# Moving x copies, conv-gate weights, exps and first loads in a hybrid decoder layer

## What was changed

Four things move. At the start the first weights wait for the first constants, and the loads of x stand differently between the weights. The copies of x to `out` go from one place behind the q projections to one copy in each pass of the GLU loop, behind the group's shuffles. The load of the second conv-gate chunk is issued one group later and waits for the last shuffle. The eight exps of an attention unit go from one tick behind a GLU group into that group, four behind the GLU value's eviction and four behind the Tanh. Beside these, the rope of q that runs on VectorE does its plain copy on VectorE and no longer on ScalarE.

```diff
-        def wload(src, col0):
+        def wload(src, col0, R=()):
...
-            cx.dma('pool', WBUF[i].ap, wv(src, col0, 512), s_wb[i], W=[WBUF[i]])
+            cx.dma('pool', WBUF[i].ap, wv(src, col0, 512), s_wb[i], R=R, W=[WBUF[i]])
...
-                     8, s * 8 + j, r1, r2, [f], [b_], *(('pool', 'pool') if E == 'pool' else ()))
+                     8, s * 8 + j, r1, r2, [f], [b_], E, 'pool' if E == 'pool' else 'dve')
...
                 for i in range(4):
-                    cx.dma('pool', wq0[i // 2][i % 2].ap, wv(w_in, 256 * (i // 2), 256, 8 * (i % 2), 8), s_wq[i], W=[wq0[i // 2][i % 2]])
+                    cx.dma('pool', wq0[i // 2][i % 2].ap, wv(w_in, 256 * (i // 2), 256, 8 * (i % 2), 8), s_wq[i],
+                           R=[cpa], W=[wq0[i // 2][i % 2]])
                 p1_load(0, order[1], 1, bufs, R=[wq0[0][0]])
                 cx.dma('sp', bq.ap, bqkv_d[:, 0:1024], s_bqkv, R=[wq0[0][1]], W=[bq])
-                p1_load(0, order[2], 2, bufs, R=[wq0[1][0]])
-                p1_load(0, order[3], 3, bufs, R=[wq0[1][1]])
+                p1_load(0, order[2], 2, bufs)
+                p1_load(0, order[3], 3, bufs, R=[wq0[1][0]])
+                p1_load(0, order[4], 4, bufs, R=[wq0[1][1]])
                 cx.dma('sp', cpb_.ap, cpack_d[:, NCA:NCP], s_c3, W=[cpb_])
-                p1_load(0, order[4], 4, bufs)
...
-            for j in range(NJ if s + 1 < NSUP else NJ - 1):
-                cx.dma('sp', out_d[row0 + j * 128:row0 + (j + 1) * 128, :], x_ext[row0 + HALO + j * 128:row0 + HALO + (j + 1) * 128, :],
-                       s_cp, R=[mix_t[7][7]], W=[out_t[s * NJ + j]], group=True)
...
             def glu_group(c, gi):
+                ue = 2 * c + gi // 2 if gi != 1 else None
...
+                if ue is not None:
+                    att_e(ue, 0)
                 bg = nbank()
...
+                if ue is not None:
+                    att_e(ue, 1)
...
-            def att_e(ui):
+            def att_e(ui, part):
...
-                for h in range(8):
+                for h in range(4 * part, 4 * part + 4):
...
+                if part == 0:
+                    return
...
-                for lag_, f in ((5, att_o), (4, att_t), (2, att_n), (1, att_e), (0, att_s)):
+                for lag_, f in ((5, att_o), (4, att_t), (2, att_n), (0, att_s)):
...
                 conv_shuffle(c)
+                if c < (NJ if s + 1 < NSUP else NJ - 1):
+                    r0 = row0 + c * 128
+                    cx.dma('sp', out_d[r0:r0 + 128, :], x_ext[r0 + HALO:r0 + HALO + 128, :], s_cp, W=[out_t[s * NJ + c]],
+                           group=True)
                 tick()
-            wgc[1] = wload(w_in, 4864)
...
             gconv(0)
             tick()
+            wgc[1] = wload(w_in, 4864, R=[rs])
             gconv(1)
```

## What the kernel has to compute

```python
def reference(x, ...):              # x (1, 16384, 2048) float32
    h = rms_norm(x, pre_norm_g)
    p = h @ w_in + b_in             # 2048 -> 5376
    q, k, v, g_attn, glu_val, glu_gate, g_conv = split(p, ...)
    q = partial_rope(q); k = partial_rope(k)       # 16 q heads, 2 kv heads of 64
    attn = sliding_window_attention(q, k, v, sinks) * silu(g_attn)  # window 128, blocks of 128
    # conformer_conv: GLU -> causal depthwise conv of 31 -> LayerNorm -> silu -> pointwise
    conv = conformer_conv(glu_val, glu_gate, ...) * silu(g_conv)
    y = concat([attn, conv]) @ w_out + b_out
    return x + rms_norm(y, post_norm_g)
```

## Baseline

| | before |
|---|---|
| median of 3 runs | 1165.51 us |
| profiled execution, its time | 1172.88 us |
| its span, slowest core (6) | 1171.3 us |
| TensorE busy (matmuls) | 1062.5 us, 91% |
| VectorE / ScalarE / GpSimd busy | 532.6 / 424.8 / 216.6 us |
| DMA queue of GpSimd, of SyncE | 80.74 MB, 60.04 MB |
| the chain that ended last: TensorE / DMA / SyncE's queue / ScalarE | 71% / 13% / 5% / 5% |

### One profiled run, no edit

One profiled execution on the slowest core, in us unless ns is written; L12 is line 12 of the kernel. 1 busy time (PEld: TensorE's weight loads), 2 busy tenths in 40 slices (PEclk: granted clock), 3 DMA queues, 4 the chain that ended last, 5 costly groups with the idle time before them and its releaser, 6 DMA issues.

```text
span 1171.3 us, 17836 instructions; the slowest of 8 cores (1146.7 to 1171.3 us)
## 1 busy us (share of the span) xinstructions
PE 1062.5 (91%) x6848; PEld 552.7 (47%) x6906; DVE 532.6 (45%) x897; ACT 424.8 (36%) x1037; POOL 216.6 (18%) x215
## 2 busy tenths in 40 slices
PE   3799999689999979999999999778999988999997
PEld 1556444345555434445544644344565543444443
DVE  3654200257576419336645540025767733742434
ACT  2532211255555526115512322135556542601111
POOL 0450000024345410000001000002444532000000
PEclk9888888799999989999999999899999998999999
DMA  9683399714644456987699509871453453992535
GB/s 204 232 128 52 69 154 158 124 39 99 104 92 86 96 146 116 167 221 184 140 152 165 102 7 173 152 136 41 99 119 84 101 127 96 173 181 44 104 72 108
DMA packets 26534, 141.93 MB, mean 121 GB/s; under 512 B 5985, under 2 KB 6369, under 8 KB 15969
## 3 DMA queue, kind: packets, MB, share of 16 engines
q0 software_dynamic: 8784, 80.74, 42.7%
q1 hardware_dynamic: 17666, 60.04, 19.2%
HBM read 171.72 MB, written 32.51 MB: 174 GB/s over the span
## 4 chain that ended last, share of the span: by engine, by line
PE 71%; DMA 13%; SPq 5%; ACT 5%; DVE 3%; issue 3%; POOL 0%; ACTq 0%; DVEq 0%; POOLq 0%
PE psum L1135 18%; PE psum L819 8%; DMA arena<-w_in 7%; PE psum L1015 7%; PE psum L827 7%; DMA arena<-arena 5%; PE psum L777 5%; PE psum L635 5%; SPq L152 5%; PE psum L1104 4%; PE psum L866 4%; PE psum L631 4%; PE psum L593 2%; ACT arena L925 2%; PE psum L530 2%
## 5 line engine op out<-in xcount | busy, mean ns | idle before, releaser
L1135 PE MATMUL psum<-arena 128*128 128x512 bf16 x939 | 207.2, 379 | 1.1
L1135 PEld LDWEIGHTS psum<-arena 128*128 128x128 bf16 x960 | 93.6, 98 | 111.4
L819 PE MATMUL psum<-arena 128*128 128x352 bf16 (+1 forms) x768 | 127.5, 321 | 16.1 <-DMA arena<-w_in 12.6
L777 PE MATMUL psum<-arena 128*128 128x512 bf16 x502 | 124.0, 412 | 9.6 <-DMA arena<-w_in 8.9
L827 PE MATMUL psum<-arena 128*128 128x352 bf16 (+1 forms) x768 | 120.7, 310 | 0.0
L1015 PE MATMUL psum<-arena 128*128 128x512 bf16 x500 | 110.9, 379 | 5.3 <-ACT arena L1019 3.0
L819 PEld LDWEIGHTS psum<-arena 128*128 128x128 bf16 x768 | 73.8, 101 | 66.7 <-issue 29.3
L925 ACT ACTIVATE arena<-psum,arena 128x128 f32<-128x128 f32 x256 | 93.9, 367 | 21.5 <-DVE arena L915 0.8
L904 DVE COPY_PREDICATED psum<-arena,psum 128x1024 f32<-128x1024 uint16 x32 | 38.7, 1210 | 138.4 <-PE psum L898 138.4
L827 PEld LDWEIGHTS psum<-arena 128*128 128x128 bf16 x768 | 75.1, 98 | 37.7
L777 PEld LDWEIGHTS psum<-arena 128*128 128x128 bf16 x512 | 53.2, 104 | 79.4 <-issue 50.6
(11 more groups left out here) (128 smaller groups left out, 1348.2 us busy)
## 6 DMA issues: line engine op xcount, KB each, us to landing
arena<-w_in POOLq DMA_DIRECT2D x12, 2048.0 KB, 22.4
arena<-x_ext SPq DMA_DIRECT2D x18, 1024.0 KB, 9.3
arena<-w_in POOLq DMA_DIRECT2D x16, 1024.0 KB, 10.2
out<-arena POOLq DMA_DIRECT2D x15, 1024.0 KB, 8.8
arena<-w_out POOLq DMA_DIRECT2D x6, 2048.0 KB, 20.8
arena<-arena SPq DMA_DIRECT2D x64, 66.0 KB, 2.0
arena<-arena SPq DMA_DIRECT2D x64, 65.9 KB, 2.0
arena<-arena SPq DMA_DIRECT2D x64, 65.9 KB, 2.0
```

Of the source, the lines that this page charges most:

```text
L777: cx.op('pe', lambda e, k=k, b=b, c0=c0, c=c: e.matmul(out=bank[b], lhsT=wga[c // 4].ap[:, k, (c % 4) * 128:(c % 4 + 1) * 128], rhs=xv[:, ...
L819: cx.op('pe', lambda e, k=k: e.matmul(out=bank[bv][:, 0:n], lhsT=wbuf.ap[:, k, o:o + 128], rhs=xv[:, k, st:st + n], start=(k == 0), stop=( ...
L1135: cx.op('pe', lambda e, k=k: e.matmul(out=bank[b], lhsT=MIX.ap[:, k, j * 128:(j + 1) * 128], rhs=wo[n][k][0].ap[:, wo[n][k][1], :], start= ...
```

## Timing with the edit

New time over old: 0.949, so faster.

The changed kernel takes 1104.00 us, the median of four runs (1102.79 to 1108.99), against 1164.39 us before, now the median of four: a ratio of 0.949 with a 95% interval of 0.945 to 0.953, by which some 59 us (55 to 64) were gained. Some executions run some per cent slower, with the cores of a die at a lower clock wherever it was recorded; every ratio here leaves these out, the 1222.55 us of before among them. The forecast was 1138 us.

A forecast was written before the change was run, and what follows sets the result against it. TensorE was taken to bound the kernel, idle about 109 of 1171 us. 18 - 5 + 11 + 5 + 2 = 31 us, of which 27 kept: 1165.5 - 27 = 1138 us, range 1120 to 1162.

The forecast's parts named there:

- the copies' term: Copies of x moved from behind the q projections into the GLU loop: 18 us returned, 5 us charged.
- The held load's term: Last shuffles of each superblock no longer collide with the 2 MB conv-gate load: 11 of 15.4 us of taps' waits return.
- Copies: 18 of 21.5 us of weight waits return: At the attention gate and GLU, TensorE waits 8.9 and 12.6 us for weights; 18 of these 21.5 us return.
- Copies: 5 us charged for contention in the loop: In the GLU loop, where the DMA share is 0.50, the moved copies' contention costs 5 us.
- Exps: 5 us of the scores' waits return: Attention scores wait 8.4 us for exps; four exps now run under the gate matmuls, so 5 us return.
- Start: 2 us: First transposes wait 19.1 us for normalised tiles; an undisturbed first x tile gains, held weights lose: 2 us net.
- rope: 0: The copy in the later ropes moves from ScalarE to VectorE, left at 0.
- Clock: 4 of 31 us taken off: Clock fell to 0.81 in the copy stretch; a busier TensorE may be granted less elsewhere, so 27 of 31 us kept.
- The way to slower: Copies in the loop delay each following shuffle; 16 taps stages wait 2 to 3 us more, about 40 us, giving 1178 us.

## Looking back

### Why the gain was twice the forecast

The step that failed is the size of the copies' term: the forecast gave 13 us for moving them out of the burst, and they measured 32. It was right that the burst delays weight loads; it left out the slow matmuls behind each wait and charged for contention that the runs hardly show. The held load's term was too small in the same way, 11 us against 19.

The main cause: in the old place the copies of x ran as a burst of 8 (then 7) transfers of 1 MB beside three 2 MB weight loads, which then landed in 37.5 us instead of 16.3 (medians, core 2), longer than the 27.8 us of half an attention gate that should hide them. TensorE waited 25.8 us for weights as the mean of the eight cores, and ran the matmuls behind such a wait at the lower clock level, which the return of the burst puts at 6.0 us of busy time. With the copies alone put back the kernel was 31.8 us slower; with the copies alone moved, the old kernel was 32.2 us faster, over half of the whole gain of 59 us. The load of the second conv-gate chunk, put back alone, cost 18.7 us and the exps 9.1 us. The three sum to 59.6 us and so to the whole of 59; each is uncertain by about 5 us, and as all three are differences to the same runs, what they leave for the start and the rope is nothing, give or take some 10 us.

Step by step:

- *Copies: 18 of 21.5 us of weight waits return.* The mechanism was right, the term too small. The 21.5 us were read on core 6, which was the slowest for its clock; cores 0 to 5 waited 26 to 30 us. All of it returned, not 18: no wait for weights is left on any core after.
- *Copies: 5 us charged for contention in the loop.* Too much, as far as the runs resolve it. With the copies left out altogether the time fell by 1 us, with an uncertainty of 5, and the waits for shuffles by 1.6 us, from 3.8 to 2.2. One copy in each pass of 22 to 24 us lands in 9.0 us (median, core 2) where a DMA share of 0.50 left room; in the burst the median was 44.6 us. Together the copies were put at 18 - 5 = 13 us and measured 32.
- *Held load: 11 us.* The collision of the 2 MB load with the last shuffles was read rightly from the longest wait, and undoing the hold alone brought back 12.4 us of shuffle waits. It cost 18.7 us, as the taps behind a late shuffle also took longer (64 of them 5.43 instead of 3.65 us), 4.0 us in all. The slack was there as forecast: no wait for the held load appeared.
- *Exps: 5 us of the scores' waits return.* With the exps put back alone, waits grew by about as much (4.1 us), but the kernel took 9.1 us longer: TensorE was also busy 6.0 us longer, 3.7 of them in the scores' matmuls and 1.8 in the GLU value's. Why is open, and with an uncertainty of 5 us some of the time may be chance.
- *Start: 2 us; rope: 0.* No gain is seen: the first matmul of the attention gate, behind the start and the q projections, begins at 128.3 us before and after (mean of cores 0 to 5), though the wait of the first transposes went from 19.5 to 18.5 us. Neither part was undone by itself.
- *Clock: 4 of 31 us taken off because a busier TensorE may be granted less.* The sign was wrong: the mean granted clock rose, from 0.967 to 0.971 on cores 0 to 5 before to 0.987 to 0.993 on all cores after. The 0.81 in the copy stretch was that of cores 6 and 7 alone, and was there from 60 us on, ahead of the copies; cores 0 to 5 show another thing. On them the clock is 1.00 while TensorE works and falls to 0.50 to 0.55, the lower of its two levels (1.2 against 2.4 GHz), in waits such as the 5.95 us for gate weights and the 13.1 us put in, and the next matmuls run at that level. TensorE's busy time fell from 1044.4 to 1031.5 us, both the mean of cores 0 to 5: 12.9 us that the forecast had not only missed but charged for in part. That the waits do this and not the traffic is shown by a wait of 13.1 us put into each superblock with no transfer behind it: the clock stood at 0.50 with a DMA share of 0.00, and 26.2 us of waits came with 4.1 us more of busy time and made the kernel 32.4 us slower. The Trainium skill, "TensorE: Matmul & The Clock Gate", part 1 on the clock gate, says that the lower rate is the default state and that activity releases it; the trace agrees, with 0.50 in the stretch without a matmul and 0.94 to 1.00 once TensorE had worked on.
- *The way to slower: shuffles delayed by the copies, 2 to 3 us at 16 taps.* Hardly happened. A copy is issued behind its group's 16 shuffles, and the next shuffles come a pass later; with the copies alone moved, waits for shuffles went from 15.4 to 16.8 us in all, mean of the cores.

So the sum that the measurements support is 32 + 19 + 9 = 60 us, where the forecast had 13 + 11 + 5 + 2 - 4 = 27.

### What to carry to other kernels

A late transfer cost TensorE its wait and then slower matmuls, here 1.8 us of them behind a wait of 5.4 us and some 2 us behind each of 13.1 us: price a removed wait at the time that the view of waits gives plus the extra length of the matmuls behind it, which the timeline shows. Take the waits of all cores and not of the slowest alone, and see first by its granted clock whether that core is like the others. A transfer that nobody waits for is not free when it runs beside loads that are just in time; ahead of charging it for its new place, look at what the DMA share there leaves. The order of issue can be enough of a tool: the load that was held until a small urgent transfer had landed brought no wait of its own and returned 19 us.

### What the runs showed of the hardware

Three 2 MB loads on GpSimd's queue and eight DRAM-to-DRAM copies of 1 MB on SyncE's slowed each other though they stand in different queues: from 16.3 to 37.9 us for a load, and from 9.0 to 45.4 us for a copy (core 2). The copy's figure also holds its wait for the copies ahead of it in its own queue, and all eight cores ran their bursts at about the same time; no run parts these shares. The granted clock is not a matter of how much the DMA engines move: 1.00 at a share of 1.46, 0.50 at 0.00. And two cores of eight can show 0.81 for 90 us while the other six, in the same stretch of the same program, show 0.98; no run here says why.
